# A hybrid attention and gated DeltaNet layer on eight cores: prefix-tile order on TensorE, and the gates' softplus one half-tile step later

## The diff under test

On TensorE, in st 0 of prefix tiles (and of the first own one), the mask matmuls of tile hs-5 come ahead of the first matmuls of the chain of tile hs-9, which wait for the state in bf16 (`Sbf`). The gates' work moves: ScalarE's `softplus` from hs % 4 == 2, st 3 to hs % 4 == 0, st 0 (the last but one thing of that step, behind the fifth `level`, which falls on that step), GpSimd's `softplus_b` from hs % 4 == 3, st 0 to hs % 4 == 0, st 1, `decays` of TensorE and VectorE and GpSimd's `parts` by four steps, and `scales` also by four steps, to hs % 4 == 1, st 0. A tanh of one column, whose result nothing reads, stands behind softplus's last logarithm. VectorE's `columns_rest` moves to the end of st 3. The order in bank 7 follows.

```diff
--- before.py
+++ after.py
@@ -198,6 +198,7 @@
 
                 KV = [SB(s1, f"KV{i}", [128, 8, 128], BF16) for i in range(5)]
                 Em = SB(s1, "Em", [128, 512])
+                unused = SB(s1, "unused", [128, NSB])
                 A0t = [SB(s1, f"A0t{i}", [128, 8, 128], BF16) for i in range(2)]
                 B0t = [SB(s1, f"B0t{i}", [128, 8, 128], BF16) for i in range(2)]
                 ABt = [SB(s1, f"ABt{i}", [128, 2, 2, 4, 64], BF16) for i in range(2)]
@@ -251,8 +252,8 @@
                         B7["rb", t_ // 4 + 1] = len(B7)
                     if t_ % 4 == 2 and 0 <= t_ // 4 < NSB:
                         B7["co", t_ // 4] = len(B7)
-                    if t_ % 4 == 3 and 0 <= t_ // 4 < NSB:
-                        B7["de", t_ // 4] = len(B7)
+                    if t_ % 4 == 0 and 0 <= t_ // 4 - 1 < NSB:
+                        B7["de", t_ // 4 - 1] = len(B7)
                     if TPRE <= t_ - 9 < T:
                         B7["po", t_ - 9] = len(B7)
 
@@ -626,16 +627,19 @@
                             if ahead:
                                 for x_ in PROJ[a]:
                                     project(*x_)
+                            mask_first = st == 0 and 0 <= hs - 5 <= TPRE and hs - 5 < T
+                            if mask_first:
+                                pre(hs - 5, st)
                             if 0 <= hs - 9 < T:
                                 chain(hs - 9, st)
-                            if 0 <= hs - 5 < T:
+                            if 0 <= hs - 5 < T and not mask_first:
                                 pre(hs - 5, st)
                             if st == 2 and hs % 4 == 1 and 0 < hs // 4 + 1 < NSB:
                                 row_scale(hs // 4 + 1)
                             if st == 2 and hs % 4 == 2 and 0 <= hs // 4 < NSB:
                                 columns(hs // 4)
-                            if st == 2 and hs % 4 == 3 and 0 <= hs // 4 < NSB:
-                                decays(hs // 4)
+                            if st == 2 and hs % 4 == 0 and 0 <= hs // 4 - 1 < NSB:
+                                decays(hs // 4 - 1)
                             if a in CONV and not ahead:
                                 convolve(CONV[a])
                             if not ahead:
@@ -753,6 +757,7 @@
                             e.activation(out=lkq[:].rearrange("p a n -> p (a n)"), in_=cc[:, 32:64], func=AF.Ln, bias=4.0 * EPS).then_inc(s_ln, 1)
                         e.wait_ge(s_ge, s + 1)
                         e.activation(out=ez[:], in_=ez[:], func=AF.Ln, bias=1.0).then_inc(s_ln, 1)
+                        e.activation(out=unused[:, s:s + 1], in_=nexpA[:, 0:1], func=AF.Tanh)
 
                     def scales(s):
                         e.wait_ge(s_gx, gx0(s + 1))
@@ -812,7 +817,7 @@
                                     silu(q)
                             if st == 0 and TPRE <= hs - 10 < T:
                                 square_o(hs - 10)
-                            if st == 0 and hs % 4 == 0 and 0 <= hs // 4 - 1 < NSB:
+                            if st == 0 and hs % 4 == 1 and 0 <= hs // 4 - 1 < NSB:
                                 scales(hs // 4 - 1)
                             if a in WEIGHT:
                                 weight_in(WEIGHT[a])
@@ -820,8 +825,8 @@
                                 keep(COPY[a])
                             for q in TANH_END.get(a, ()):
                                 silu(q)
-                            if st == 3 and hs % 4 == 2 and 0 <= hs // 4 < NSB:
-                                softplus(hs // 4)
+                            if st == 0 and hs % 4 == 0 and 0 <= hs // 4 - 1 < NSB:
+                                softplus(hs // 4 - 1)
                             if st == 1 and 4 <= hs + 7 < 4 * NSB:
                                 square_x(hs + 7)
 
@@ -1019,20 +1024,20 @@
                                 first_weight(CV[a])
                             if st == 2 and hs % 4 == 2 and 0 <= hs // 4 < NSB:
                                 columns(hs // 4)
-                            if st == 2 and hs % 4 == 3 and 0 <= hs // 4 < NSB:
-                                decays(hs // 4)
+                            if st == 2 and hs % 4 == 0 and 0 <= hs // 4 - 1 < NSB:
+                                decays(hs // 4 - 1)
                             if 0 <= m < T // 2:
                                 level(m, lst)
-                            if st == 2 and hs % 4 == 2 and 0 <= hs // 4 < NSB:
-                                columns_rest(hs // 4)
-                            if st == 2 and hs % 4 == 3 and 0 <= hs // 4 < NSB:
-                                decays_rest(hs // 4)
+                            if st == 2 and hs % 4 == 0 and 0 <= hs // 4 - 1 < NSB:
+                                decays_rest(hs // 4 - 1)
                             if st == 2 and TPRE <= hs - 10 < T:
                                 cat_dn(hs - 10 - TPRE)
                             if st == 3 and TPRE <= hs - 5 < T:
                                 pre_own(hs - 5)
                             for q in SILU_END.get(a, ()):
                                 silu(q)
+                            if st == 3 and hs % 4 == 2 and 0 <= hs // 4 < NSB:
+                                columns_rest(hs // 4)
 
                 def pool_deep(e):
                     def pre(n, st):
@@ -1200,10 +1205,10 @@
                                 first_sums(hs - 6)
                             if 0 <= hs - 5 < T:
                                 pre(hs - 5, st)
-                            if st == 0 and hs % 4 == 3 and 0 <= hs // 4 < NSB:
-                                softplus_b(hs // 4)
-                            if st == 3 and hs % 4 == 3 and 0 <= hs // 4 < NSB:
-                                parts(hs // 4)
+                            if st == 1 and hs % 4 == 0 and 0 <= hs // 4 - 1 < NSB:
+                                softplus_b(hs // 4 - 1)
+                            if st == 3 and hs % 4 == 0 and 0 <= hs // 4 - 1 < NSB:
+                                parts(hs // 4 - 1)
                             if st == 3 and hs % 4 == 0 and 0 < hs // 4 + 1 < NSB:
                                 x_scale(hs // 4 + 1)
                             if st == 1 and TPRE <= hs - 10 < T:
```

## The computation

```python
u = rms_norm(h, mix_norm_gain)
proj = u @ w_in
aq, ak, av, dqkv, dgate, da, db = jnp.split(proj, SPLITS, axis=-1)
o_att = rms_norm(chunked_rel_attention(aq, ak, av, ...), att_out_gain)
dq, dk, dv = jnp.split(silu(causal_conv4(dqkv)), 3, axis=-1)
log_decay = -exp(a_log) * softplus(da + dt_bias)
beta = sigmoid(db)
# chunks of 64 rows, per head
decay = cumsum(log_decay)
l_mask = tril(exp(decay_i - decay_j))
T = strict(k_beta @ k.T * l_mask) + I        # solved against v_beta and k_beta * exp(decay)
S = 0
for each chunk:
    v_new = value - k_cumdecay @ S
    o = q_decay @ S + (q @ k.T * l_mask) @ v_new
    S = S * exp(decay_last) + k_tail.T @ v_new
o_dn = rms_norm(o, dn_out_gain) * silu(dgate)
h = h + concat([o_att, o_dn]) @ w_out
h = h + square(relu(rms_norm(h, ffn_norm_gain) @ w_ff1)) @ w_ff2
```

## Baseline

| | us |
|---|---|
| three runs, median (lowest to highest) | 1659.53 (1573.02 to 1682.54) |
| the profiled execution's own time | 1570.64 |
| its span, slowest core (core 5, role (10, 9)) | 1569.6 |
| core 1, same role | 1563.5 |
| cores 2 and 6, role (20, 7) | 1553.1 and 1556.0 |
| cores 3 and 7, role (26, 6) | 1566.8 and 1554.7 |
| cores 0 and 4, role (2, 10) | 1468.1 and 1469.7 |
| busy on core 5: PE, ACT, POOL, DVE | 1377.0 (88%), 758.3 (48%), 688.9 (44%), 604.7 (39%) |

### Its profile

How to read it: one execution, slowest core, us unless ns; L and a number is a source line. 1 busy time by engine, 2 the same in 40 slices (tenths; PEclk the granted TensorE clock), 3 DMA queues, 4 the chain that set the end, 5 groups by cost and what they waited for, 6 DMA issues and landing times. The chain is left out here.

```text
span 1569.6 us, 41260 instructions; the slowest of 8 cores (1468.1 to 1569.6 us)
## 1 busy us (share of the span) xinstructions
PE 1377.0 (88%) x15006; PEld 842.3 (54%) x15006; DVE 604.7 (39%) x1148; ACT 758.3 (48%) x1523; POOL 688.9 (44%) x973
## 2 busy tenths in 40 slices
PE   2688888999999998759887888759999999999998
PEld 1245555555565555523443444328676577577563
DVE  1348676565676767833333333442000000100101
ACT  5356666566566556755645556515342242233220
POOL 3566575656465654357443331107242243144130
PEclk9789999999999998669999999969999999999999
DMA  8634233132230201335353453574012022112101
GB/s 247 183 115 129 70 123 123 46 106 69 83 109 2 83 3 69 109 109 187 95 173 113 147 172 124 184 246 175 15 68 81 14 68 81 41 50 73 55 15 69
DMA packets 50487, 157.99 MB, mean 101 GB/s; under 512 B 5728, under 2 KB 5728, under 8 KB 48736
## 3 DMA queue, kind: packets, MB, share of 16 engines
q1 hardware_dynamic: 50272, 155.16, 30.7%
HBM read 129.98 MB, written 25.17 MB: 99 GB/s over the span
## 5 line engine op out<-in xcount | busy, mean ns | idle before, releaser
L1938 POOL TENSOR_TENSOR aT<-arena 128x256 bf16<-128x256 f32 x288 | 177.5, 618 | 296.9 <-ACT arena L1886 296.4
L585 PE MATMUL ps<-uA,WW 128*128 128x512 bf16 x800 | 204.9, 399 | 33.1 <-ACT WW L723 10.6
L1886 ACT ACTIVATE arena<-ps 128x256 f32<-128x256 f32 x288 | 110.3, 384 | 181.1 <-PE ps L1833 175.8
L585 PEld LDWEIGHTS ps<-uA,WW 128*128 128x128 bf16 x800 | 75.5, 102 | 122.9 <-issue 60.8
L1583 ACT ACTIVATE PT<-ps 128x512 bf16<-128x512 f32 x160 | 86.6, 594 | 83.1 <-PE ps L1473 82.0
L773 ACT ACTIVATE prw<-ps 128x512 bf16<-128x512 f32 x100 | 60.0, 600 | 113.1 <-PE ps L585 111.9
L1929 DVE TENSOR_TENSOR arena<-ps,arena 128x512 f32<-128x512 f32 x36 | 24.9, 691 | 226.4 <-PE ps L1848 226.4
L1833 PE MATMUL ps<-arena,W1a 128*128 128x256 bf16 x960 | 107.4, 275 | 2.0 <-PEq L1315 2.0
L1444 PE MATMUL ps<-uA,WW 128*128 128x512 bf16 x352 | 86.0, 389 | 21.1 <-PEq L140 7.9
L1833 PEld LDWEIGHTS ps<-arena,W1a 128*128 128x128 bf16 x960 | 94.6, 99 | 14.8 <-issue 2.2
L663 ACT ACTIVATE ABt<-ps 128x1024 bf16<-128x1024 f32 x76 | 77.4, 1019 | 36.5 <-PE ps L396 32.2
(11 more groups left out here) (287 smaller groups left out, 3249.6 us busy)
## 6 DMA issues: line engine op xcount, KB each, us to landing
arena<-w_ff SPq DMA_DIRECT2D x64, 512.0 KB, 4.6
arena<-xsT SPq DMA_DIRECT2D x36, 512.0 KB, 4.2
out<-arena SPq DMA_DIRECT2D x36, 512.0 KB, 3.2
arena<-out SPq DMA_DIRECT2D x34, 512.0 KB, 4.7
xtok<-xs SPq DMA_DIRECT2D x32, 512.0 KB, 4.6
arena<-w_in SPq DMA_DIRECT2D x28, 512.0 KB, 5.0
arena<-xs SPq DMA_DIRECT2D x18, 512.0 KB, 5.5
u_keep<-uA SPq DMA_DIRECT2D x6, 1024.0 KB, 6.3
```

Of the source, the lines that this page charges most:

```text
L585: m = e.matmul(bank[:, 0:512], lhsT=Wc(kt, c0, c0 + 128), rhs=U[:, kt, :], start=(kt == 0), stop=(kt == 7))
L1886: e.activation(out=rz[z % 2], in_=ps[z % 4][:, 0:SBT], func=AF.Relu).then_inc(s_rz, 1)
L1938: e.tensor_tensor(out=aT[ob % 2][:, ft, :], in0=rz[z % 2], in1=rz[z % 2], op=ALU.mult).then_inc(s_aT, 1)
```

## Forecast, written ahead of the run

TensorE was taken to bound the deep stage, losing mostly the wait for the state. For core 5, 5 us (order) plus 14 (table loads), less 3 for lost slack, took 1571 to 1555 us; range 1528 to 1652.

## On the chip

Run time went down by 1.0%.

| | after, us |
|---|---|
| six runs, median (lowest to highest); the kernel before in six runs beside them: 1617.30 (1571.60 to 1682.54) | 1558.24 (1551.23 to 1642.42) |
| span of the profiled execution, slowest core (core 5) | 1552.4 |
| core 1, same role (10, 9) | 1547.7 |
| cores 2 and 6, role (20, 7) | 1539.9, 1544.0 |
| cores 3 and 7, role (26, 6) | 1546.4, 1550.6 |

The ratio is 0.990, with a 95% interval of 0.9878 to 0.9922: about 16 us off 1572, and within 2%.

What follows compares the result with a forecast made beforehand.

Steps and rivals of the forecast that it cites:

- within 2%: The whole kernel's time: the outcome of a change of at most 2% either way, given a chance of 0.73.
- largest term: Core 5, ScalarE's function-table loads moved into idle time: some 14 us saved.
- The step that failed: ScalarE's two table loads leave TensorE's path: 2 us in five prefix blocks, 1 us in four to five own blocks.
- The step on the order: Mask matmuls fill half of TensorE's wait for the state's copy: about 20 us on core 7, 5 us on core 5.
- The way to slower: Gates' results, without slack, come 4 us late in each of nine to ten blocks: about 1608 us; slower, chance 0.07.
- the 3 us: Core 5's sum: 3 us taken off the gain for lost slack of the gates' results.

## Afterwards

### Why the prediction was near in the total and wrong in its parts

The forecast was 1555 us from a profiled 1571, 1% less, and "within 2%" as the likeliest case. Measured were 1558.24 us as the median and a ratio of 0.990 (0.9878 to 0.9922). The direction and the size of the total came out, but by luck: its largest term was too high by about 12 us, and gains that it had not counted filled the place.

- **Main cause.** The move of the gates' work is what made the kernel faster: with it alone the ratio was 0.9912, about 14 of the 16 us, and TensorE's new order alone measured 0.9953. What the move brought differs by role. Cores 3 and 7, with 52 prefix tiles, had ended last in 20 of 25 executions of the kernel before, at 1568.6 us on average; they came down to 1543.7 us, and 21 to 22 of these 25 us are the function-table loads (30.5 us in their old place, 8.9 us in the new one, measured by taking the loads out of each kernel). Cores 1 and 5 then set the end, or nearly. They went from 1565.5 to 1550.7 us, and hardly by the loads: with no loads in either kernel, the same change still took them from 1555.2 to 1543.3 us. The largest part found there is VectorE's `columns_rest`, two small operations. Put back ahead of the copy that opens the inverse's powers (`B0t`), they made cores 1 and 5 6.7 us slower and the ratio 0.9931. TensorE then waited 1.7 to 1.8 us for that copy once per block and ran at 1.2 GHz for 3.4 us behind each such wait. What is left of the 14.8 us, some 6, was not split; the order measured by itself gives 3 to 5 of it, and the decays' matmuls in another tile were not tried alone.
- **The step that failed: 14 us for the table loads on core 5.** The forecast took 2 us per prefix block and 1 us per own block, with both loads on TensorE's path before and hidden after. On cores 1 and 5, taking both loads out saved 9.8 us in the kernel before and 7.4 us in the kernel after, so moving them was worth about 2 us, with some 4 us of doubt. Both halves of the step were off. In the old place, own tiles had next to nothing to win: without the loads the own stretch went from 289.1 to 287.4 us, 1.7 us in four and a half blocks, and the prefix stretch from 267.2 to 259.4, 7.8 us in five. In the new place, the loads were hidden only in prefix tiles: without them the own stretch still fell from 287.7 to 282.8 us, and the prefix stretch by 3.3 us, most of it in the last tiles ahead of the own ones. There ScalarE's gap was too short: the projection's copy queued behind the loads, and TensorE stood up to 1.58 us for it. So own tiles gained nothing: core 1's four own tiles went from 68.21 to 68.03 us; 3.2 us were won in two tiles and 3.2 us were paid back in a third. On cores 3 and 7, with 13 blocks ahead of their own tiles, the mechanism held (21 to 22 us).
- **The step on the order.** It started from a reading that TensorE loses mostly the wait for the state's copy. That holds on core 7 (40.7 of 77 us of waits between 60 and 640 us) and not on core 5, where it was 8.9 of 36 us in prefix tiles. Half of it was to be filled, 5 us on core 5. With the order alone cores 1 and 5 ended 2.6 us earlier, and in two other comparisons 2.7 and 4.9 us, so 5 us was not far off. On cores 3 and 7 the forecast was 20 us; the wait shrank from 40.7 to 13.8 us on core 7, and the prefix stretch by 7 of 654 us, the span by 11.5. The next wait (for `B0t`, 14.0 to 20.7 us) grew, and TensorE stood at 1.2 GHz for 34 to 41 us instead of 10. The forecast had let a busier TensorE lose some clock; it was the other way about. The clock fell behind the waits that were left, and in the whole change, with TensorE busier, the mean granted clock of cores 1 and 5 rose from 0.962 to 0.967.
- **A part that the forecast did not see.** `columns_rest` looked too small to count: two operations of 32 columns. One of them took 1.45 us in the trace, beside GpSimd's work, ahead of a copy that TensorE awaited.
- **The way to slower did not come.** The gates' results now have no spare tile; the forecast took off 3 us for that and feared 4 us lost per block. In the kernel after no wait of TensorE for the split decays shows on core 5 or 7 between 60 and 640 us, and the only one for the sums ahead of them is 0.3 us, so no run shows the 3 us either. But how near such a danger is was shown by moving `columns_rest` alone, with softplus left in its old place: softplus then waited 2.82 us at a time, and the kernel became 3.6% slower.
- **The dummy tanh did nothing for the kernel's time.** Without it the ratio was 0.9900, the same. The second load then stands ahead of the state's copy in prefix tiles. On cores 3 and 7 it seems to cost some 6 us (1543.7 to 1550.0 us), but those cores are rarely the last any more.

One thing agrees with the Trainium skill, "ScalarE: Activation LUTs", section "What ACT_TABLE_LOAD costs": it gives about 1283 ns for a load, and every load in these traces is 1.28 us. The same section adds a drain of about 1380 ns to each switch. This trace does not show it: in the prefix rows of the kernel after, the load starts 0.02 us after the exponential ended (406.24 + 0.25 to 406.51), and the logarithm starts 0.02 us after the load. The measurement decides: a switch here costs ScalarE 1.3 us.

### What to carry to other kernels

Before a block of work is moved into another engine's idle time, look at the gap in every stage that the code serves, the one that sets the end first: a gap of 3.35 us in prefix tiles hid two loads, and the shorter gaps of own tiles gave back all that was won. Price the work in its old place by stage as well: in own tiles the loads had cost next to nothing where they were. Where several cores end close together, look at several executions to see which ones set the end; the one that was profiled here showed the rarer case. A wait that shrinks by 27 us is not 27 us of time; compare the tile's period, and look at the granted clock behind the waits that are left. And read the duration of small operations in the trace ahead of a handover: 32 columns can take 1.45 us when the neighbour engine is busy.

### What the hardware showed that was not expected

VectorE's operation on 128 x 32 elements took from 192 to 3747 ns on core 7 before the change (median 1454), and from 172 to 2193 after it. In both traces of core 7, each of the 23 that took longer than 0.2 us ended 0.04 to 0.06 us from the end of an instruction of GpSimd; of the nine short ones, 0.17 to 0.19 us, eight ended 0.37 us or more from any. VectorE and then GpSimd, kernel after, core 7:

```profile
392.12 2.11 DVE L931 SCALAR_TENSOR_TENSOR nz<-zz 128x32 f32<-128x32 f32 x1
394.15 1.06 DVE L932 TENSOR_SCALAR zp<-zz 128x32 f32<-128x32 f32 x1
```

```profile
391.83 2.35 POOL L1108 TENSOR_TENSOR uA<-arena,rbc 128x1024 bf16<-128x1024 f32 x1 [0.36 <-DMA arena<-xsT]
394.14 1.04 POOL L1068 TENSOR_TENSOR Scl<-Sst,sc 128x512 f32<-128x512 f32 x1
```

The first ends at 394.23, GpSimd's first at 394.18; the second at 395.21, GpSimd's second at 395.18. Twice in a row VectorE was let go within 0.05 us of GpSimd's end. The Trainium skill, "SBUF — State Buffer", section "Who interferes with whom", says that a VectorE instruction with two inputs in SBUF contends with a GpSimd instruction that reads SBUF, that some `tensor_scalar` forms can too, and that whichever issues first holds the shared ports for the whole instruction while the other is blocked. These rows agree. No run here took GpSimd's work away, so the cause itself is read from the times and was not tried.

The price of a wait was the other surprise. With `columns_rest` put back, waits of 1.72, 1.76 and 1.77 us on core 1 were each followed by 3.4 us at a granted clock of 1.2 GHz, so that each cost about 1.7 us more than itself (an estimate: half of 3.4).
